# A conditioned hybrid decoder layer: x turned by token tiles, modulation blocks with held weights, rows made by pairs

### Which function is being tuned?

```python
mod = (jax.nn.silu(c) @ w_ada + b_ada)[:, None, :]          # w_ada (1024, 6144)
sh1, sc1, gt1, sh2, sc2, gt2 = jnp.split(mod, 6, axis=-1)
h = rmsnorm(x, g_mix) * (1 + sc1) + sh1
z = h @ w_in                                                # w_in (1024, 7688)
...                                                         # pooling mixer, mLSTM, merge
x = x + gt1 * (merged @ w_out)
h2 = rmsnorm(x, g_ffn) * (1 + sc2) + sh2
gate, up = jnp.split(h2 @ w_gu, 2, axis=-1)
x = x + gt2 * ((jax.nn.silu(gate) * up) @ w_down)
```

### What does the change do?

The diff does five things. x is loaded one token tile at a time ahead of all modulation blocks, and each tile is turned into two PSUM banks and copied at once. The sums of squares are taken by ScalarE per token, from the tile as loaded. Ten modulation blocks are made with the weights as the held operand and nine columns moving, in the order 0, 4, 1, 5, ..., with three buffers; the result needs no turning, and VectorE adds the bias. Blocks 8 and 9 are made between the products of the first two units, and their loads follow the spill of x in the queue. The rows are made by pairs of feature blocks as the blocks arrive: VectorE forms x * scale / rms, ScalarE adds the shift and rounds to the high part, VectorE cuts off the low part; the 64 sample columns are done for two feature blocks in one instruction. GpSimd has no part in it.

```diff
@@ constants
+ADA_EARLY = (0, 4, 1, 5, 2, 6, 3, 7, 8, 9)
+ADA_FIRST = KT
+X_RING, ADA_RING = 3, 3
...
@@ loads (sync)
+            def ada_load(e):
+                if e >= ADA_RING:
+                    wait_full(sp, round_full, R_ADA + e - ADA_RING)
+                sp.dma_start(ada_slots[e % ADA_RING], w_cols(w_ada[0], 256 * ADA_EARLY[e], 256)
+                             ).then_inc(eada_in[e % ADA_RING], 16)
+
+            def x_load(j):
+                src = x_prompt[0, P * j:P * j + P] if j < 8 else x_sample.rearrange("b t d -> (b t) d")
+                sp.dma_start(xtok[0:P if j < 8 else SMP, j, :], src).then_inc(x_in[j], 16)
...
-            sp.dma_start(xtok[:, 0:8, 0:512], xp[:, :, 0:512]).then_inc(x_in[0], 16)
...
-            ada_load(0)
-            sp.dma_start(xtok[:, 0:8, 512:1024], xp[:, :, 512:1024]).then_inc(x_in[1], 16)
-            for a in range(1, ADA0 // 2):
-                ada_load(a)
-                if a in (5, 6):
-                    load(a - 5, w_cols(w_in[0], GATE_COL if a == 5 else 0))
-            late_ada_load(0)
+            for j in range(TT):
+                x_load(j)
+            for e in range(ADA_FIRST):
+                ada_load(e)
+                if e in (3, 4):
+                    load(e - 3, w_cols(w_in[0], GATE_COL if e == 3 else 0))
+            sp.wait_ge(xt_free, TT)
+            sp.dma_start(z[Z_X:Z_X + KT].rearrange("k p t -> p k t"), xT[:, :, :]).then_inc(x_spilled, 16)
+            for e in range(ADA_FIRST, len(ADA_EARLY)):
+                ada_load(e)
             for j in range(2):
                 load(2 + j, w_cols(w_in[0], P * (1 + j)))
-
-            for s in range(2):
-                sp.wait_ge(tile_free[s], KT // 2)
-            sp.dma_start(z[Z_X:Z_X + KT].rearrange("k p t -> p k t"), xT[:, :, :]).then_inc(x_spilled, 16)
-
+            late_ada_load(0)
             late_ada_load(1)
@@ GpSimd
-            for k in range(KT):
-                pool.wait_ge(xsq_ready, k + 1)
-                if k == 0:
-                    pool.tensor_copy(xssq[:, :], xsq[:, 0, :]).then_inc(ssq_ready, 1)
-                else:
-                    pool.wait_ge(ssq_ready, k)
-                    pool.tensor_tensor(xssq[:, :], xssq[:, :], xsq[:, k % 2, :], ALU.add).then_inc(ssq_ready, 1)
-            wait_full(pool, tile_free, T_SS)
-            for k in range(KT):
-                pool.tensor_tensor(xn[:, k, :], xT[:, k, :], xssq[:, :], ALU.mult).then_inc(xn_ready, 1)
@@ ScalarE
+            for j in range(TT):
+                rows = P if j < 8 else SMP
+                act.wait_ge(x_in[j], 16)
+                if j:
+                    act.wait_ge(xsq_ready, j)
+                act.activation(rstdb[0:rows, 0:D], xtok[0:rows, j, :], ACT.Square, accum_out=xsum[0:rows, j:j + 1]
+                               ).then_inc(xsq_ready, 1)
...
+            for p in range(KT // 2):
+                act.wait_ge(hs32_ready, 3 * p + 3)
+                act.activation(act_hi[:, 2 * p:2 * p + 2, SEQ:T], stage[:, :, SEQ:T], ACT.Copy).then_inc(hhi_ready, 1)
+                for k in (2 * p, 2 * p + 1):
+                    act.wait_ge(h32_ready, k + 1)
+                    act.activation(act_hi[:, k, 0:SEQ], stage[:, k % 2, 0:SEQ], ACT.Identity, bias=mod[:, SH1 + k, 0:1]
+                                   ).then_inc(hhi_ready, 1)
+                if p == 1:
                     split_hi(0)
                     split_hi(1)
@@ VectorE
+            def take_x(j):
+                n = P if j < 8 else SMP
+                dve.wait_ge(xt_full, j + 1)
+                dve.tensor_copy(xT[:, :, P * j:P * j + n], x_banks(j)[:, :, 0:n]).then_inc(xt_free, 1)
...
+            for p in range(KT // 2):
+                k0 = 2 * p
+                if p:
+                    early_mod(2 * p)
+                early_mod(2 * p + 1)
...
+                for k in (k0, k0 + 1):
+                    dve.scalar_tensor_tensor(out=stage[:, k % 2, 0:SEQ], in0=xT[:, k, 0:SEQ], scalar=amp1[:, k, 0:1],
+                                             in1=rstdb[:, 0:SEQ], op0=ALU.mult, op1=ALU.mult).then_inc(h32_ready, 1)
...
+                if p == 1:
+                    split_lo(0)
+                    split_lo(1)
...
+                for k in (k0, k0 + 1):
...
+                    dve.scalar_tensor_tensor(out=act_lo[:, k, 0:SEQ], in0=stage[:, k % 2, 0:SEQ],
+                                             scalar=mod[:, SH1 + k, 0:1], in1=act_hi[:, k, 0:SEQ].bitcast(F32),
+                                             op0=ALU.add, op1=ALU.subtract).then_inc(h_ready, 1)
@@ TensorE
+            def early_ada(e):
+                r = R_ADA + e
+                pe.wait_ge(eada_in[e % ADA_RING], 16 * (e // ADA_RING + 1))
+                take(r)
+                w = ada_slots[e % ADA_RING]
+                for col in range(2):
+                    for kk in range(KT):
+                        ins = pe.matmul(misc[:, r % 2, GRP * col:GRP * col + GRP], w[:, kk, P * col:P * col + P], cT[:, kk, :],
+                                        start=(kk == 0), stop=(kk == KT - 1))
+                ins.then_inc(round_full[r % 2], 1)
...
+            for j in range(TT):
+                turn_x(j)
...
+            for e in range(2):
+                early_ada(e)
+            pe.wait_ge(xt_free, TT)
+            pe.wait_ge(diag_ready, 1)
+            sum_partitions(T_SS, diag1)
+            for e in range(2, ADA_FIRST):
+                early_ada(e)
...
+            def late_of_early(kk):
+                if kk in (2, 5):
+                    early_ada(ADA_FIRST + (kk == 5))
+
-            two_units(0, T_GATE, h_ready)
+            two_units(0, T_GATE, h_ready, late_of_early)
```

More of the change, by code:

```diff
@@ L59 @@
 U_L1, U_L2, U_GM, U_BP, U_BM, U_OUT, U_FFN = 1, 29, 45, 53, 57, 65, 73
-T_SS, T_GATE, T_L1, T_L2, T_YP, T_BP, T_BM, T_OUT, T_N2, T_FFN = 8, 9, 10, 38, 62, 66, 74, 82, 90, 91
+T_SS, T_GATE, T_L1, T_L2, T_YP, T_BP, T_BM, T_OUT, T_N2, T_FFN = 0, 1, 2, 30, 54, 58, 66, 74, 82, 83
 T_GM = T_L2 + U_GM - U_L2
@@ L67 @@
 ADA0 = 20
-A_NORM = KT
-R_SS = R_ADA + 2 * (A_NORM - 1)
-R_L1 = R_ADA + ADA0 + 1
+ADA_EARLY = (0, 4, 1, 5, 2, 6, 3, 7, 8, 9)
+ADA_FIRST = KT
+X_RING, ADA_RING = 3, 3
+R_L1 = R_ADA + len(ADA_EARLY)
 L1_CUTS = ((0, 2), (2, 4), (4, 6), (6, 8), (8, 14))
@@ L82 @@
 R_N2 = R_NOUT + 1
-def ada_rounds(a):
-    r = R_ADA + 2 * a + (a >= A_NORM - 1)
-    return r, r + 1
 def last_tile(n):
@@ L150, in trunk @@
         xtok = sb(early, "xtok", [P, TT, D])
-        xn = xtok[:, :, :].rearrange("p j d -> p (j d)")[:, 0:KT * T].rearrange("p (k t) -> p k t", t=T)
         xT = sb(early, "xT", [P, KT, T])
-        xsq = sb(early, "xsq", [P, 2, T])
-        xssq = sb(early, "xssq", [P, T])
+        ada_w2 = sb(early, "ada_w2", [P, KT, 256])
+        rstdb = sb(early, "rstdb", [P, T])
+        xsum = sb(early, "xsum", [P, TT])
+        sb(early, "to_ada_w", [P, 112])
         ada_w = sb(early, "ada_w", [P, 2, KT, 256])
@@ L170, in trunk @@
         cc, csig = stage[0:GRP, 0, 0:D], stage[0:GRP, 1, 0:D]
-        mod_rows = negg_s[0:GRP, :, :].rearrange("p h t -> p (h t)")
+        ada_slots = (ada_w[:, 0, :, :], ada_w[:, 1, :, :], ada_w2[:, :, :])
+        diag1 = xtok[:, 0:2, :].rearrange("p j d -> p (j d)")[:, 0:T]
         mixer = ExitStack()
@@ L288, in trunk @@
         small_in, nrow_in, ulast_in, wpool_in = sem("small_in"), sem("nrow_in"), sem("ulast_in"), sem("wpool_in")
-        x_in = [sem(f"x_in{j}") for j in range(3)]
+        x_in = [sem(f"x_in{j}") for j in range(TT)]
+        eada_in = [sem(f"eada_in{j}") for j in range(ADA_RING)]
+        xt_full, xt_free = sem("xt_full"), sem("xt_free")
         raw_in, raw_free = pair("raw_in"), pair("raw_free")
-        ada_in, ada_free = pair("ada_in"), pair("ada_free")
+        ada_in = pair("ada_in")
         chi_ready, c_ready = sem("chi_ready"), sem("c_ready")
@@ L298, in trunk @@
         csig_ready, silu_ready = sem("csig_ready"), sem("silu_ready")
-        xsq_ready, ssq_ready, xn_ready = sem("xsq_ready"), sem("ssq_ready"), sem("xn_ready")
+        xsq_ready, rstd_ready, emod_ready = sem("xsq_ready"), sem("rstd_ready"), sem("emod_ready")
         std_ready, diag_ready, x_spilled = sem("std_ready"), sem("diag_ready"), sem("x_spilled")
         h32_ready, hhi_ready, h_ready = sem("h32_ready"), sem("hhi_ready"), sem("h_ready")
+        hs32_ready, hlo_ready = sem("hs32_ready"), sem("hlo_ready")
         dve_step, act_step, pool_step = sem("dve_step"), sem("act_step"), sem("pool_step")
@@ L358, in bank, with x_banks @@
             return misc[0:rows, r % 2, 0:n]
+        def x_banks(j):
+            b = 2 * (j % X_RING)
+            return dense[:, b:b + 2, :].rearrange("p b (k t) -> p (b k) t", t=P)
         def smp3(ap):
@@ L403, in late_ada_load @@
                 else:
-                    wait_free(sp, ada_free, a)
+                    wait_full(sp, round_full, R_L1 - 1)
                 sp.dma_start(ada_w[:, 0, :, :], w_cols(w_ada[0], i * (256 * per) + 256 * a, 256)
```

(147 more changed lines are left out.)

### What does the profiler show before the change?

How to read it: one execution, slowest core, us unless ns; L and a number is a source line. 1 busy time by engine, 2 the same in 40 slices (tenths; PEclk the granted TensorE clock), 3 DMA queues, 4 the chain that set the end, 5 groups by cost and what they waited for, 6 DMA issues and landing times.

```text
span 2070.2 us, 28559 instructions
## 1 busy us (share of the span) xinstructions
PE 1985.3 (96%) x11631; PEld 1887.0 (91%) x11631; DVE 769.0 (37%) x1326; ACT 465.9 (23%) x670; POOL 188.3 (9%) x267
## 2 busy tenths in 40 slices
PE   7699999999999999999999977999999999999997
PEld 3499999999999997777999977999999999999997
DVE  2632221222333333223634446423432442343246
ACT  2333221222433432222202112111111111111113
POOL 3401006401000002120000003000000000000000
PEclk9799999999999999999999988999999999999999
DMA  8535334452343246453622220111111111111112
GB/s 255 188 121 163 124 122 132 146 154 66 99 129 103 88 132 164 133 190 108 221 84 84 85 61 21 41 51 41 41 51 41 41 50 41 41 41 51 41 51 87
DMA packets 225074, 200.84 MB, mean 97 GB/s; under 512 B 13155, under 2 KB 202391, under 8 KB 225007
## 3 DMA queue, kind: packets, MB, share of 16 engines
q1 hardware_dynamic: 215886, 166.31, 26.9%
q10 hardware_dynamic: 7721, 29.25, 3.6%
q0 software_dynamic: 1408, 4.46, 0.7%
HBM read 150.19 MB, written 49.92 MB: 97 GB/s over the span
## 4 chain that ended last, share of the span: by engine, by line
PE 93%; DVE 4%; ACT 1%; issue 1%; DMA 1%; DVEq 0%; ACTq 0%; SPq 0%
PE dense L1706 79%; PE misc L1992 2%; PE misc L1979 1%; PE misc L1795 1%; PE misc L1918 1%; PE misc L1922 1%; PE misc L1891 1%; DVE stage L1187 1%; PE misc L1920 1%; PE misc L1820 1%; PE misc L1819 1%; DVE stage L1188 1%; PE misc L1901 1%; DVE act_lo L1194 1%; PE misc L2091 0%
## 5 line engine op out<-in xcount | busy, mean ns | idle before, releaser
L1706 PE MATMUL dense<-act_hi,w_hi 128*128 128x384 f32 (+1 forms) x2808 | 647.1, 338 | 27.1 <-DVE act_lo L1194 24.4
L1706 PE MATMUL dense<-act_lo,w_hi 128*128 128x384 f32 (+1 forms) x2808 | 622.8, 330 | 0.0
L1706 PE MATMUL dense<-act_hi,w_lo 128*128 128x384 f32 (+1 forms) x2808 | 622.3, 330 | 0.0
L1706 PEld LDWEIGHTS dense<-act_hi,w_hi 128*128 128x128 f32 x2808 | 482.4, 189 | 51.4 <-issue 34.5
L1706 PEld LDWEIGHTS dense<-act_hi,w_lo 128*128 128x128 f32 x2808 | 483.7, 189 | 0.0
L1706 PEld LDWEIGHTS dense<-act_lo,w_hi 128*128 128x128 f32 x2808 | 482.3, 189 | 0.0
L1179 DVE TENSOR_TENSOR w_lo<-raw,w_hi 128x1024 fp32r<-128x1024 f32 x139 | 176.7, 1272 | 469.9 <-ACT w_hi L813 469.1
L813 ACT ACTIVATE w_hi<-raw 128x1024 fp32r<-128x1024 f32 x139 | 147.0, 1058 | 396.0 <-PE dense L1706 395.6
L1638 DVE SCALAR_TENSOR_TENSOR hmT<-dense,mod,hmT 128x768 f32<-128x768 f32 x80 | 81.4, 1018 | 69.0 <-PE dense L1706 68.5
L905 ACT ACTIVATE stage<-dense 128x768 f32<-128x768 f32 x52 | 42.2, 811 | 285.3 <-PE dense L1706 285.2
L1706 PE MATMUL dense<-a_lo,w_hi 128*128 128x384 f32 (+1 forms) x480 | 106.3, 329 | 0.0
(11 more groups left out here) (295 smaller groups left out, 1550.3 us busy)
## 6 DMA issues: line engine op xcount, KB each, us to landing
z_scratch<-stage ACTq DMA_DIRECT2D x52, 544.0 KB, 2.7
raw<-in_w_in_dram SPq DMA_DIRECT2D x53, 512.0 KB, 3.8
ada_w<-in_w_ada_dram SPq DMA_DIRECT2D x24, 1024.0 KB, 5.2
raw<-in_w_gate_up_dram SPq DMA_DIRECT2D x44, 512.0 KB, 3.7
stage<-z_scratch SPq DMA_DIRECT2D x24, 544.0 KB, 3.6
raw<-in_w_down_dram SPq DMA_DIRECT2D x22, 512.0 KB, 3.5
qkv<-z_scratch SPq DMA_DIRECT2D x8, 1024.0 KB, 6.9
cs<-in_state_mlstm_c_dram SPq DMA_DIRECT2D x32, 256.0 KB, 5.1
```

What stands on the lines that cost most here:

```text
L1706: ins = pe.matmul(tile(k, c), w[:, n % 2, off:off + P], x[:, xr, t0:t1], start=(first and p == 0), stop=(last and p == 2))
```

### How long did it take before?

| | before |
|---|---|
| median of 3 runs | 2071.3 us |
| profiled execution: its own time | 2071.99 us |
| profiled execution: span of the trace | 2070.2 us |
| TensorE busy (matmul) | 1985.3 us, 96% |
| VectorE busy | 769.0 us, 37% |
| ScalarE busy | 465.9 us, 23% |
| GpSimd busy | 188.3 us, 9% |
| chain that ended last: TensorE, VectorE, ScalarE, DMA | 93%, 4%, 1%, 1% |
| moved by DMA | 200.84 MB, mean 97 GB/s |

### What was predicted before the run?

It took a serial prologue, then TensorE, as the bound, with loads setting the start after the change. The first two units end at 50 + 24 + 5 + 6 = 85 instead of 120 us: 2071.3 - 34 = 2037 us, range 2029 to 2047.

### Did it help?

The edit hardly moved the run time (-0.27%).

The changed kernel takes 2065.67 us, the median of 11 runs (2063.03 to 2068.88), against 2071.3 us before (2067.56 to 2073.27, 11 runs). The ratio is 0.9973, with a 95% interval of 0.9965 to 0.9982: 5.6 us faster, where 34 us had been forecast.

The account below looks back on a forecast made before the run.

Parts of the forecast that it names:

- TensorE needs 2.7 us per block, by 18 small products in 3.01: Early modulation blocks before the first dense product: TensorE takes 2.7 us each, less than the 3.3 us of each block's transfer.
- blocks at the low clock: Slow end of the range: early modulation blocks at the low clock, first dense product near 60 us, kernel at 2047 us.
- The start: First dense product: loads of 11 + 27 + 3 us after a start at 6 give 47, so near 50 us.
- The products of the two units: Dense products of the first two units: 24 us at full clock.
- The two late blocks: Blocks 8 and 9, put among the products of the first two units: 5 us together.
- The stall of block 8 behind the store of x to HBM (the spill): Within the first two units: block 8 lands near 62 us, TensorE asks near 56; 6 us in the sum.
- The loads set the start, near 50 us.: Prologue: loads of x, eight blocks and two weight units set the first dense product's start, near 50 us.
- GpSimd's part slows VectorE, and the change ends that.: Prologue rows: while GpSimd runs, VectorE's small steps on 64 columns take 2.41 us against 0.22 alone; the change drops GpSimd's part.
- Blocks 8 and 9 stall behind the spill for 6 us.: During the first two units: both blocks queue behind the spill of x, 10.6 us at 411 GB/s; stall 6 us.
- TensorE at 1.2 GHz because it waits for each block, and an end at 127 us: Blocks and first units at 1.2 GHz, plus stalls: units end at 127 us, kernel 2078; slower by over 0.2% had 0.02.
- Nothing is given back later.: After the first two units: the gain of about 34 us stays whole to the kernel's end.

### Why the forecast of 34 us was wrong and only 5.6 us came

**The main cause.** The change makes the modulation blocks with the weights held and nine columns moving. The eight blocks ahead of the first dense product take 6.2 to 6.35 us of TensorE each, 50.6 us together, at a granted clock of 0.50 (1.2 GHz) from 40 us on, and set its start at 74.6 us; the forecast had 2.7 us each and a start near 50 us. With the same held weights but 126 instead of nine columns moving in each product, so more arithmetic and nothing less to do, the granted clock was 1.00 from 30 to 50 us, the four blocks in that stretch took 3.7 us each, and the kernel took 2046.2 instead of 2065.7 us. So 19.5 of the missing 28.6 us (2065.7 - 2037) came back with the clock; in the two traces the first two units end 17.7 us sooner, 11.9 us by the earlier start and 5.9 us by faster dense products. The low clock came although TensorE had no gap. By the Trainium skill ("TensorE: Matmul & The Clock Gate", What's actually happening) the throttled state is the default and activity releases it; in this trace the rows of TensorE and of its weight loads were busy 10.00 of 10 us from 40 to 70 us and the granted clock stayed at 0.50.

**The step that failed.** It is "TensorE needs 2.7 us per block, by 18 small products in 3.01", less than the 3.3 us of its transfer, so that the loads and not TensorE would set the start. A block takes 6.35 us. Two things were wrong in the 2.7. First, the count: the row of 18 records came from nine products in the code, as each float32 product of this kernel leaves two records, each with a weight load of its own. A block's 16 products are 32 such passes, not 16; at the row's own 0.167 us they make 5.35 us. Second, the clock: that row began at 2.4 GHz and ended at 1.2, so its mean belongs to neither. 32 passes take 3.63 us at 2.4 GHz (a block between the dense products, and the four middle blocks of the run with 126 columns at 3.7) and 6.35 us at 1.2. The low clock alone would not have made TensorE the limit: 16 passes at 0.198 us (6.35 / 32) are 3.2 us, as an estimate. The forecast's range did hold blocks at the low clock, but with a start near 60 us; that a block is twice as many passes is what it lacked. No run changes the count alone. As an estimate from the Trainium skill ("TensorE: Matmul & The Clock Gate", LDWEIGHTS), columns / 1.2 ns is 107 ns per load of 128 columns, 3.4 us for 32. The trace agrees roughly at full clock, with 3.63 us, and not at the low one, with 6.35 us; there the measurement decides.

**The sum, term by term.** The two units ended at 111.7 us instead of 85, 26.7 us late. The start: 74.6 instead of 50, +24.6. The products of the two units: 8.67 + 10.62 + 10.63 = 29.9 instead of 24 us, +5.9, since after each stretch of blocks the first of them ran at 1.2 GHz (granted clock 0.50 from 88 to 90 us). The two late blocks: 3.47 + 3.48 = 7.0 instead of 5, +2. The stall of block 8 behind the store of x to HBM (the spill): 0 instead of 6, -6. That is 26.5. The profiled execution, at 2063.03 us, was also 2.6 us faster than the median, and the forecast and the median lie 28.6 us apart.

**"The loads set the start, near 50 us."** Wrong. The ten-microsecond stretches from 40 to 60 us have a DMA share of 0.45 and 0.60. Even with only a quarter of the blocks' products the start came at 54.6 us, held back by VectorE: its addition of the bias gives TensorE the PSUM bank back and stands behind the rows of a pair, and TensorE waited 6.51 and 8.59 us for it. That this limit lay hidden behind the blocks is shown by one edit made in three kernels, VectorE's bias additions moved ahead of the low parts of a pair's rows: it changed nothing in the changed kernel (2066.2 us), moved the start from 62.7 to 55.4 us with 126 columns, and took 18.0 us off the kernel in which the early blocks hold the conditioning vectors again (2067.6 to 2049.6).

**"GpSimd's part slows VectorE, and the change ends that."** The traces bear it out; no run isolated it. In the kernel before, the same instructions of VectorE ran at two speeds, until GpSimd ended at 92.03 us and after it:

```profile
86.83 2.86 DVE L1188 TENSOR_SCALAR stage<-xtok,amp,mod 128x1024 f32<-128x1024 f32 x1
...
93.67 0.81 DVE L1188 TENSOR_SCALAR stage<-xtok,amp,mod 128x1024 f32<-128x1024 f32 x1
```

The small steps on the 64 sample columns took 2.41 us and then 0.22; after the change they take 0.28 us for two feature blocks. The start came 18.9 us sooner in spite of the dear blocks, because VectorE's rows no longer stand between the blocks and the first dense product (22.7 us of the chain before, none after). How much of that is GpSimd's absence and how much that the rows are now made by pairs beside the blocks was not measured. The Trainium skill says that GpSimd shares its SBUF interfaces with VectorE and contends with instructions that have two SBUF inputs ("GPSIMD Engine Reference", Specifications); the trace before agrees, with 2.41 against 0.22 us for an addition of two inputs.

**"Blocks 8 and 9 stall behind the spill for 6 us."** Not in the changed kernel, where TensorE asked for block 8 at 83.5 us: its load was issued at 61.2 us, behind the store of x, and landed 13.7 us later. The mechanism is real: with 126 columns moving and the additions moved up the start was 55.4 us, TensorE waited 4.19 us for block 8 and ran it in 6.68 instead of 3.57 us, and the seven microseconds won at the start were gone. The kernel took 2046.5 us, as with the additions in their old place.

**TensorE at 1.2 GHz because it waits for each block, and an end at 127 us.** This was the forecast's strongest way to the other side. The low clock came, but with no wait: TensorE has no gap from 20.9 us on. The stalls did not come, and the two units ended at 111.7 us.

**"Nothing is given back later."** Right: from the end of the two units to the end of the trace it is 1950.3 us before and 1949.6 us after.

**Held weights or moving weights.** Putting the old orientation back in the early blocks (conditioning vectors held, 256 columns of weights moving) gave 2067.6 us alone and 2049.6 us together with the earlier additions, where the changed kernel with those additions took 2066.2 us: with the additions out of the way, held weights with nine columns cost 16.6 us. A block with moving weights costs 16 passes of 256 columns at full clock and 4.36 us with its copy and turning. Held weights take less only at full clock: 3.7 us with 126 columns moving, 6.35 us with nine at the low clock. From the kernel with 126 columns moving (2046.2 us) to the one with a quarter of the blocks' products (2033.8 us) the two units end 11.7 us sooner: 8.1 at the start (62.7 to 54.6), 5.6 by the two late blocks (2 x 3.57 to 2 x 0.79), less 2.0 for products begun at the low clock.

### What carries over to other kernels?

Before pricing TensorE work by the products in the code, count the records that one product leaves in the trace, and price it at both clocks. Here a stream of held weights with nine columns moving kept TensorE busy without a gap and still at 1.2 GHz, and repeating the moving columns in the same instruction gave 19.5 us back; that is a cheap trial. When one engine's work ahead of a stage shrinks, look in the order of the others for what returns its buffers, and for the first load queued behind a large store: here the moved additions were worth nothing while the blocks were the limit, and where they won 7 us at the start, the load behind the store took them all back.

### What did the runs show of the hardware that was not expected?

- The granted clock stayed at 0.50 from 40 to 70 us with TensorE and its weight loads busy 10.00 of 10 us in each window. With the same weight loads and 14 times the columns it was 1.00 from 30 to 50 us.
- The clock also fell behind a block and not in it: block 8 with nine columns ran at 1.00 (83.5 to 86.9 us), and the dense products behind it found 0.50 from 88 to 90 us. Behind the same block with 126 columns they ran at 1.00.
- At full clock a pass with 126 moving columns cost no more than one with nine: 64 passes in 7.31 us against 32 in 3.63 us, 0.114 us each. The row of weight loads is busy all along beside them (64 loads in 7.38 us).
- Passes of a weight load and nine columns followed the clock: 32 in 3.63 us at 2.4 GHz and in 6.35 us at 1.2. The records of the loads alone go from 0.19 to 0.33 us.
- While GpSimd multiplied, a full row of VectorE with one tensor input and scalars per partition was slowed as well, 2.86 against 0.81 us, and not only the additions of two inputs.
